# Convolution taps on VectorE instead of GpSimd, with one low half made earlier and the running sums cut to the rows that use them

**Profile.** One profiled execution on the slowest core, in us unless ns is written; L12 is line 12 of the kernel. 1 busy time (PEld: TensorE's weight loads), 2 busy tenths in 40 slices (PEclk: granted clock), 3 DMA queues, 4 the chain that ended last, 5 costly groups with the idle time before them and its releaser, 6 DMA issues.

```text
span 314.8 us, 4903 instructions; the slowest of 8 cores (312.8 to 314.8 us)
## 1 busy us (share of the span) xinstructions
PE 299.6 (95%) x1842; PEld 255.3 (81%) x1842; DVE 251.1 (80%) x346; ACT 205.0 (65%) x272; POOL 27.9 (9%) x30
## 2 busy tenths in 40 slices
PE   5899999999999999999999799998999999999991
PEld 4688899998898898977998475676788888888980
DVE  1599985457735769966999989789999889999965
ACT  1898762337914878487664716387578888877851
POOL 0000100000000000020237505400000000000012
PEclk9999999999999999999999999999999999999996
DMA  6999995209898896999999998899999999999801
GB/s 114 288 310 279 304 332 197 69 8 257 246 202 272 249 323 217 279 250 326 337 345 304 318 298 284 274 315 276 338 348 333 298 322 335 344 336 342 276 2 67
DMA packets 26962, 83.53 MB, mean 265 GB/s; under 512 B 3483, under 2 KB 6939, under 8 KB 26940
## 3 DMA queue, kind: packets, MB, share of 16 engines
q1 hardware_dynamic: 26796, 83.10, 84.7%
q10 hardware_dynamic: 144, 0.13, 0.4%
HBM read 82.14 MB, written 1.08 MB: 264 GB/s over the span
## 4 chain that ended last, share of the span: by engine, by line
PE 85%; DVE 10%; DMA 2%; issue 1%; ACT 1%; SPq 0%; DVEq 0%; ACTq 0%
PE banks L527 16%; PE banks L528 15%; PE banks L529 15%; DVE w_lo L977 6%; PE banks L843 4%; PE banks L521 4%; PE banks L522 4%; PE banks L520 4%; PE banks L547 3%; PE banks L810 3%; PE banks L551 3%; PE banks L555 2%; DMA x_raw<-in_xT 2%; PE banks L890 1%; PE banks L678 1%; PE banks L679 1%
## 5 line engine op out<-in xcount | busy, mean ns | idle before, releaser
L977 DVE TENSOR_TENSOR w_lo<-w_raw,w_hi 128x1024 fp32r<-128x1024 f32 x93 | 112.6, 1240 | 17.2 <-ACT w_hi L1429 16.9
L1429 ACT ACTIVATE w_hi<-w_raw 128x1024 fp32r<-128x1024 f32 x93 | 96.6, 1059 | 34.2 <-PE banks L529 16.7
L527 PE MATMUL banks<-w_hi,features 128*128 128x512 f32 (+1 forms) x296 | 107.0, 361 | 2.7 <-DVE w_lo L977 1.9
L528 PE MATMUL banks<-w_lo,features 128*128 128x512 f32 (+1 forms) x296 | 104.1, 352 | 0.0
L529 PE MATMUL banks<-w_hi,features 128*128 128x512 f32 (+1 forms) x296 | 103.8, 351 | 0.0
L527 PEld LDWEIGHTS banks<-w_hi,features 128*128 128x128 f32 x296 | 55.7, 188 | 13.8 <-issue 2.4
L529 PEld LDWEIGHTS banks<-w_hi,features 128*128 128x128 f32 x296 | 55.6, 188 | 7.9
L528 PEld LDWEIGHTS banks<-w_lo,features 128*128 128x128 f32 x296 | 55.7, 188 | 7.2 <-issue 0.5
L520 PE MATMUL banks<-features,w_hi 128*128 128x320 f32 (+2 forms) x80 | 24.4, 305 | 0.0
L521 PE MATMUL banks<-features,w_lo 128*128 128x320 f32 (+2 forms) x80 | 24.3, 304 | 0.0
L522 PE MATMUL banks<-features,w_hi 128*128 128x320 f32 (+2 forms) x80 | 24.2, 303 | 0.0
(11 more groups left out here) (236 smaller groups left out, 429.7 us busy)
## 6 DMA issues: line engine op xcount, KB each, us to landing
w_raw<-in_w SPq DMA_DIRECT2D x97, 512.0 KB, 11.1
tail<-in_w SPq DMA_DIRECT2D x20, 512.0 KB, 11.8
w_more<-in_w SPq DMA_DIRECT2D x18, 512.0 KB, 12.2
x_raw<-in_xT SPq DMA_DIRECT2D x7, 512.0 KB, 10.7
rs_b<-in_w SPq DMA_DIRECT2D x5, 512.0 KB, 12.6
w_raw<-in_w SPq DMA_DIRECT2D x7, 128.0 KB, 8.8
x_raw<-in_xT SPq DMA_DIRECT2D x2, 256.0 KB, 7.4
bias<-dist_scratch_near SPq DMA_DIRECT2D x4, 128.0 KB, 5.7
```

Of the source, the lines that this page charges most:

```text
L527: pe.matmul(dst, act(0), w_hi[:, s, c], start=first, stop=False)
L528: pe.matmul(dst, act(0), w_lo[:, s, c], start=False, stop=False)
L977: dve.tensor_tensor(w_lo[:, s, :], raw_at(u), w_hi[:, s, :].bitcast(F32), ALU.subtract).then_inc(w_lo_done, 1)
L1429: act.activation(w_hi[:, s, :], raw_at(u), ACT.Copy).then_inc(w_hi_done, 1)
```

**Starting point.**

| what | value |
|---|---|
| device time, median of 3 runs | 315.77 us (315.52 to 339.81) |
| the profiled execution's own time | 316.53 us |
| its span, slowest core | 314.8 us (cores 312.8 to 314.8) |
| TensorE matmul (PE) busy | 299.6 us, 95% of the span |
| VectorE (DVE) busy | 251.1 us, 80% |
| ScalarE (ACT) busy | 205.0 us, 65% |
| GpSimd (POOL) busy | 27.9 us, 9% |
| chain that ended last | PE 85%, DVE 10%, DMA 2% |
| mean granted TensorE clock | 0.992 on the slowest core |

**Reference program.**

```python
h = rmsnorm(x, norm_mix_g)
z = h @ w_in
a_u, a_v, b_b, b_c, b_x, c_q, c_k, c_v, d_z, gates = jnp.split(z, split_at, axis=-1)
y_a = gmlp_spatial_gate(a_u, a_v, ...) @ w_a_out      # gelu, layer norm of v, causal mix
y_b = (b_b * causal_short_conv(b_c * b_x, b_conv)) @ w_b_out
y_c = dilated_mixture(c_q, c_k, c_v, rel_bias) @ w_c_out
y_d = multiscale_pool(d_z, d_w, d_scale) @ w_d_out    # trailing means of 2, 4, 8, 16 tokens, minus d_z
merged = sum(sigmoid(gate_i) * y_i)
x = x + merged @ w_o
x = x + jnp.square(jax.nn.relu(rmsnorm(x) @ w_ff1)) @ w_ff2
return rmsnorm(x, final_g)

def causal_short_conv(z, w):                          # 3 taps, 256 channels
    zp = jnp.pad(z, ((0, 0), (2, 0), (0, 0)))
    return w[0] * zp[:, 0:S] + w[1] * zp[:, 1:1 + S] + w[2] * zp[:, 2:2 + S]
```

**Change tried.** GpSimd no longer makes the taps. VectorE makes them, one tile of 128 channels at a time: two multiplications by a per-partition scalar, and four multiply-and-adds, placed behind the three low halves that were there. The low half of the unit that takes Bb.0's slot is made just ahead of the taps, where it stood behind the layer norm's statistics. GpSimd makes each running sum only in the rows and the tile that a window needs, in eight operations on one tile where there were four on two tiles, and it clears no sums beforehand. The finished sums of all four windows now lie in one tile, so that VectorE reads them with one operation for the ratios and two for the means, where there were four and four.

```diff
@@ gpsimd
-            def doubled(dst, src, back):
-                link(pool.tensor_tensor(dst[:, :, back:], src[:, :, back:], src[:, :, 0:NEAR - back], ALU.add))
+            def doubled(dst, src, window, tile, rows=slice(0, P)):
+                first, back = window - 1, window // 2
+                return pool.tensor_tensor(dst[rows, tile, first:], src[rows, tile, first:], src[rows, tile, first - back:NEAR - back], ALU.add)
...
-            for sums in sums_of.values():
-                link(pool.memset(sums, 0.0))
             pool.wait_ge(near_ready, 1)
-            doubled(sums_of[2], d_z, 1)
-            doubled(sums_of[4], sums_of[2], 2)
-            doubled(sums_of[8], sums_of[4], 4)
-            pool.tensor_tensor(sums_of[16][:, :, 8:], sums_of[8][:, :, 8:], sums_of[8][:, :, 0:NEAR - 8], ALU.add).then_inc(sums_set, 1)
-            def tapped(back):
-                taps = col[:, C_CONV + 2 * (2 - back):C_CONV + 2 * (2 - back) + 2].unsqueeze(2).to_broadcast([P, 2, P])
-                return pool.tensor_tensor(conv_out if back == 0 else tap_out[:, back - 1], conv_p[:, :, HALO - back:NEAR - back], taps, ALU.mult)
-            pool.wait_ge(near_ready, 2)
-            tapped(0)
-            tapped(1)
-            link(tapped(2))
-            link(pool.tensor_tensor(tap_out[:, 0], tap_out[:, 0], tap_out[:, 1], ALU.add))
-            pool.tensor_tensor(conv_out, conv_out, tap_out[:, 0], ALU.add).then_inc(conv_ready, 1)
+            low_rows, high_rows = slice(0, P // 2), slice(P // 2, P)
+            link(doubled(window_sums, d_z, 2, 0, low_rows))
+            link(doubled(twos, d_z, 2, 0, high_rows))
+            link(doubled(twos, d_z, 2, 1))
+            link(doubled(window_sums, twos, 4, 0, high_rows))
+            link(doubled(fours, twos, 4, 1))
+            link(doubled(window_sums, fours, 8, 1, low_rows))
+            link(doubled(eights, fours, 8, 1, high_rows))
+            doubled(window_sums, eights, 16, 1, high_rows).then_inc(sums_set, 1)
+            pool.wait_ge(sums_set, 1)
+            pool.wait_ge(conv_ready, 1)
             pool.wait_ge(mix_in, 16 * MIX_DMAS)
@@ vector, means
-                for tile, rows, sums in pieces:
-                    s = sums[rows, tile, HALO:HALO + 16]
-                    ins = dve.tensor_tensor(s, s, col[rows, C_RATIO + 16 * tile:C_RATIO + 16 * tile + 16], ALU.mult)
-                link(ins)
-                for tile, rows, sums in pieces:
...
+                s = window_sums[:, :, HALO:HALO + 16]
+                link(dve.tensor_tensor(s, s, col[:, C_RATIO:C_RATIO + 32].rearrange("p (a b) -> p a b", a=2), ALU.mult))
+                for tile in range(2):
...
@@ vector
             turned_out(3)
-            refill("Bc", "Bx.0", "Bx")
+            refill("Bc", "Bx.0", "Bx", "Bb.0")
+            dve.wait_ge(near_ready, 2)
+            at_back = lambda back, tile: (conv_p[:, tile, HALO - back:NEAR - back], col[:, C_CONV + 2 * (2 - back) + tile:C_CONV + 2 * (2 - back) + tile + 1])
+            for tile in range(2):
+                val, scalar = at_back(1, tile)
+                ins = dve.tensor_scalar(tap_out[:, 0, tile], val, scalar, None, ALU.mult)
+            link(ins)
+            for tile in range(2):
+                val, scalar = at_back(2, tile)
+                ins = dve.scalar_tensor_tensor(out=tap_out[:, 0, tile], in0=val, scalar=scalar, in1=tap_out[:, 0, tile], op0=ALU.mult, op1=ALU.add)
+            link(ins)
+            for tile in range(2):
+                val, scalar = at_back(0, tile)
+                ins = dve.scalar_tensor_tensor(out=conv_out[:, tile], in0=val, scalar=scalar, in1=tap_out[:, 0, tile], op0=ALU.mult, op1=ALU.add)
+            ins.then_inc(conv_ready, 1)
             dve.wait_ge(g_th, 1)
@@ vector, after the statistics and the subtraction of the mean
-            refill("Bb.0")
```

More of the change, by code:

```diff
@@ L255, in build @@
         d_z, conv_c, conv_p = near(13, 0), near(13, 2 * NEAR), near(15, 0)
-        sums_of = {2: near(14, 0), 4: near(14, 2 * NEAR), 8: more_sums[:, 0], 16: more_sums[:, 1]}
+        window_sums, twos, fours, eights = near(14, 0), near(14, 2 * NEAR), more_sums[:, 0], more_sums[:, 1]
         conv_out = row(15, 2 * NEAR, 256).rearrange("p (a b) -> p a b", a=2)
@@ L1212, in means @@
                 dve.wait_ge(sums_set, 1)
-                pieces = [(i // 2, slice(64 * (i % 2), 64 * (i % 2) + 64), sums_of[2 << i]) for i in range(4)]
-                for tile, rows, sums in pieces:
-                    s = sums[rows, tile, HALO:HALO + 16]
-                    ins = dve.tensor_tensor(s, s, col[rows, C_RATIO + 16 * tile:C_RATIO + 16 * tile + 16], ALU.mult)
-                link(ins)
-                for tile, rows, sums in pieces:
-                    ins = dve.scalar_tensor_tensor(out=pool_z[rows, tile, :].rearrange("p (r i) -> p r i", r=RES), in0=stored(sums[rows, tile, HALO:NEAR]), scalar=col[rows, C_WINV + tile:C_WINV + tile + 1],
-                                                   in1=stored(d_z[rows, tile, HALO:NEAR]), op0=ALU.mult, op1=ALU.subtract)
+                s = window_sums[:, :, HALO:HALO + 16]
+                link(dve.tensor_tensor(s, s, col[:, C_RATIO:C_RATIO + 32].rearrange("p (a b) -> p a b", a=2), ALU.mult))
+                for tile in range(2):
+                    ins = dve.scalar_tensor_tensor(out=pool_z[:, tile, :].rearrange("p (r i) -> p r i", r=RES), in0=stored(window_sums[:, tile, HALO:NEAR]), scalar=col[:, C_WINV + tile:C_WINV + tile + 1],
+                                                   in1=stored(d_z[:, tile, HALO:NEAR]), op0=ALU.mult, op1=ALU.subtract)
                 ins.then_inc(pool_set, 1)
```

**Forecast.** The prediction took TensorE as the bound, busy 95% of the span. The 1.65 us low-half wait goes, a new wait of about 1.1 us opens, matmuls start near 177.1 instead of 178.0: net gain 0.9 us, 314.9 us (313.8 to 316.1).

**Outcome.** Run time stayed within half a per cent, down by 0.39%.

The changed kernel takes 314.46 us (median; 314.11 the lowest), the kernel before 315.76 us (315.19 the lowest). The ratio is 0.9961, 95% interval 0.9951 to 0.9972: faster by 0.4%, or 1.2 us (0.9 to 1.5). The prediction was 314.9 us. Times are medians of all executions; ratios and traces leave out those that a lower TensorE clock of a whole die disturbed.

What follows compares the result with a forecast made beforehand.

Steps and rivals of the forecast that it cites:

- The new wait: TensorE ahead of the branch's matmuls: a wait of about 1.1 us for conv_gated opens, leaving net gain 0.9 us.
- The four low halves: On VectorE: all four end at about 172.0, each taking 1.14 us alone where three took 1.46 each.
- The statistics' part of the chain: On VectorE behind the taps: about 2.6 us where it took 2.9, so conv_gated ends near 177.0.
- added taps: On VectorE behind the low halves: six 128x128 operations of up to 0.28 us, about 1.7 us with two links, until 173.8.
- The contention: VectorE's low halves beside GpSimd's taps: 1.46 us each against 1.14 alone, a stretch that goes away with the taps.
- What was put at nothing: Means about 1.5 us shorter on VectorE, GpSimd's sums by some operations; TensorE waits for neither, so no gain.
- The square root on ScalarE: The layer norm's root comes 1.5 us later and delays high halves that have some slack.
- strongest way to lose: VectorE runs no faster without GpSimd: taps take 2.5 us, product at 179, TensorE 1 us later, time 316.8 us.

**Why the prediction was right.**

**The cause.** TensorE stood still for 1.65 us in the convolution's stage, waiting for a low half that VectorE made only after the layer norm's statistics. The change makes that half first, and the wait is gone on every core. Of the 1.65 us, 1.2 are gained, because TensorE then waits 0.45 us for the convolution's product. The stretch of TensorE's work that holds these waits, from the two transposes of `b_gate` to the first matmul behind the pooled and the gated product, shows what each part gives, each kernel on all eight cores:

| kernel | stretch, us | time against before |
|---|---|---|
| before | 10.95 to 11.02 | 1 |
| only the low half moved | 10.41 to 10.46 | 0.9978 (0.9962 to 0.9994) |
| also the short sums and means; taps still on GpSimd | 10.13 to 10.15 | 0.9968 (0.9956 to 0.998) |
| the full change | 9.79 to 9.80 | 0.9961 (0.9951 to 0.9972) |
| the full change with the low half put back | 11.15 and 11.16 on two cores, 12.78 to 12.89 on six | 1.0035 (1.002 to 1.005) |
| the full change with unused taps on GpSimd beside it | 11.76 to 11.80 on three cores, 13.21 to 13.48 on five | 1.0064 (1.0042 to 1.0086) |

In this order the low half's place gives 0.55 us, the shorter means 0.3 and the taps' move 0.35. The row with the low half put back shows that they don't simply add up: without the low half's new place the other parts bring nothing and cost 0.2 us, and 1.6 us more on six cores whose clock fell. So the moved call is what the gain depends on, and the other parts shorten the waits that come to light behind it.

**The new wait.** The prediction said that a wait for the convolution's product would open in its place, of 1.1 us, and leave 0.9 us of gain. It opened, at 0.45 us, and the gain was 1.2 us (0.9 to 1.5).

**What was mis-sized.** The four low halves were put at 4.6 us and took 4.62, and the taps at 1.7 us and took 1.7. The statistics' part of the chain, from the layer norm's first operation to the product, was put at 2.6 us for 2.9 before and took 2.24. Its first operation alone, 128x512 with both inputs in SBUF, went from 1.22 to 0.68 us once GpSimd was idle; the prediction had applied the contention to the low halves and only a part of it here. That is 0.36 us. The rest of the 0.65 us is TensorE, which was ready 0.1 us later than supposed, and times that had been rounded up. One rounding stands in the sum itself: it has the product's matmuls of the kernel before start at 178.0, where the row shows 177.85, and from the row it gives 0.75 us of gain and not 0.9. The statistics' 2.6 us came with no working, so that the sum came within 0.3 us of the measured gain is in part luck.

**The taps' move by itself.** The prediction weighed 1.7 us of added taps against contention that ends. That was right in kind: with the taps put back on GpSimd and all else as changed, the four low halves took 6.11 us instead of 4.62 and the first layer norm operation 1.22 instead of 0.68, which is 2.0 us lost for 1.7 us won. The wait for the product was then 0.79 instead of 0.45 us, and the time 0.9968 of before against 0.9961, which is within the intervals. The move of the taps is worth 0.35 us by the traces of all cores, and the times can't resolve that.

**The contention.** The prediction took the longer low halves as contention with GpSimd's taps. That is shown: with five unused tap operations on GpSimd beside the changed kernel the low halves took 6.12 us again, TensorE waited 2.43 us, and the time was 1.0064 of before. The Trainium skill says in "SBUF — State Buffer", section "SBUF: two separate sides", that VectorE and GpSimd share a pair of ports which one holds for a whole instruction while the other blocks, and that a VectorE operation with two SBUF inputs contends with a GpSimd operation that reads SBUF. The traces agree that the two slow each other: the low half, with two such inputs, went from 1.15 to 1.5 us, and GpSimd's tap multiplication from 0.61 us just ahead of the low halves to 1.58 beside them. That one engine blocks for a whole instruction can't be read from these lengths. The taps are not the only such work: in the kernel before, the low half that TensorE waited for ran beside GpSimd's causal mask and took 1.72 us.

```profile
173.67 4.03 POOL L476 TENSOR_SCALAR_AFFINE_SELECT late<-late 32x512 f32<-32x512 f32 x4
```

In the changed kernel the four low halves are made by 171.3, before the mask begins at 173.2.

**What was put at nothing.** The prediction held that TensorE waits for neither the means nor GpSimd's sums. In the kernel before and in the changed one that is so. But VectorE's part of the means fell from 2.6 to about 0.95 us, and without that the gain would have been smaller: with only the low half moved, TensorE came to the pooled product before the old means were ready, and lost 0.37 us there. GpSimd's sums did not get shorter, they took 5.7 us where they took 4.7, and nothing waited for them. The square root on ScalarE came 1.4 us later, where 1.5 was predicted, and TensorE waited for no high half.

**The other side.** The prediction's strongest way to lose was that VectorE's work would not run faster without GpSimd's, at 316.8 us. It did run faster. The price was too low, though: with VectorE stretched and the taps on it, the time was 1.0064 of before, 2.0 us more, where the prediction had 1.0. The three cores that kept their clock lost 0.8 us in this stretch; the rest is the lower clock of the other five, which the prediction had left out.

**What to carry to other kernels.**

When the busiest engine waits for one item in another engine's queue, look first at what stands ahead of that item: the cheapest gain here was to move it, and the next waits behind it tell how much of the gain stays. Work that nothing waits for can become such a wait once the first is gone, so check its slack against the new times. Compare kernels from start to start over the stretch that holds the waits, since the waits alone left out 0.27 us of a wait of 0.37. An operation taken off a slow engine pays less by the time it took there than by what it did to its neighbour, so compare the neighbour's instruction lengths with that engine busy and idle. Before you accept a slightly longer wait of TensorE, look at the granted clock behind it.

**What the runs showed of the hardware that was not expected.**

A wait of 1.6 to 1.7 us in this stage left TensorE's granted clock at 1.00 on all eight cores of the kernel before. With waits of 1.8 to 1.9 us, in the full change with the low half put back, the granted clock fell to 0.50 (1.2 GHz) for 3 to 4 us on six of eight cores; with waits of 2.4 us, in the full change with unused taps on GpSimd, it did on five of eight. By an estimate from the mean clock of each microsecond it fell between the last half microsecond of the wait and 1.3 us after the matmuls had begun again. Two cores with the same wait of 1.80 us took 4.51 and 6.15 us for the same 14 matmuls, so where the wait was only 0.15 us longer than before, the lower clock cost 1.6 us more on those cores, and the slowest core sets the time. Why some cores kept their clock after the same wait isn't settled by these runs, and that the length of the wait decides isn't shown: the kernels were not compared with waits of several lengths and all else alike.
